# Expert weights dealt to the partitions in runs of 8 KB, activations turned by strided columns

**Profiler page.** One profiled execution on the slowest core, in us unless ns is written; L12 is line 12 of the kernel. 1 busy time (PEld: TensorE's weight loads), 2 busy tenths in 40 slices (PEclk: granted clock), 3 DMA queues, 4 the chain that ended last, 5 costly groups with the idle time before them and its releaser, 6 DMA issues.

```text
span 1622.4 us, 19459 instructions
## 1 busy us (share of the span) xinstructions
PE 1372.0 (85%) x7575; PEld 890.3 (55%) x7575; DVE 698.7 (43%) x1381; ACT 439.7 (27%) x951; POOL 127.2 (8%) x157
## 2 busy tenths in 40 slices
PE   3999999998899489899189999999988966989970
PEld 2766765566677344444067676556666743444430
DVE  3542476764312622222537136676541253322227
ACT  2331124553212212112023211355431140221210
POOL 1000002101000010000210000030110001000001
PEclk9999988899899689999689899799999987999995
DMA  7250020311160159998623112030236004999954
GB/s 192 64 169 27 14 53 23 101 61 71 69 217 0 66 196 344 340 305 286 199 33 80 38 27 40 22 115 1 79 117 217 30 14 163 304 338 335 330 190 171
DMA packets 192156, 220.73 MB, mean 136 GB/s; under 512 B 48008, under 2 KB 164184, under 8 KB 189880
## 3 DMA queue, kind: packets, MB, share of 16 engines
q1 hardware_dynamic: 172632, 147.53, 30.4%
q0 software_dynamic: 12336, 49.82, 8.7%
q10 hardware_dynamic: 7088, 22.02, 3.6%
HBM read 187.48 MB, written 31.83 MB: 135 GB/s over the span
## 4 chain that ended last, share of the span: by engine, by line
PE 66%; DMA 13%; DVE 8%; ACT 4%; issue 3%; SPq 1%; DVEq 1%; ACTq 1%; PEldq 1%; POOL 0%; POOLq 0%; PEld 0%
PE ps L524 15%; DMA over<-in_moe_w_up 10%; PE ps L1031 8%; PE ps L960 8%; PE ps L480 7%; PE ps L1047 3%; PE ps L799 2%; PE ps L581 2%; PE ps L917 2%; SPq L2323 1%; DVE zT L2184 1%; PE ps L841 1%; PE ps L887 1%; DVE over L1565 1%; PE ps L494 1%
## 5 line engine op out<-in xcount | busy, mean ns | idle before, releaser
L1159 ACT ACTIVATE over<-ps 128x512 f32<-128x512 f32 (+11 forms) x390 | 186.5, 508 | 419.0 <-PE ps L524 138.6
L1031 PE MATMUL ps<-over 128*128 128x512 f32 x512 | 235.4, 615 | 25.0 <-DMA over<-in_moe_w_up 23.2
L524 PE MATMUL ps<-xT,wslot 128*128 128x296 f32 x960 | 249.4, 418 | 0.0
L524 PEld LDWEIGHTS ps<-xT,wslot 128*128 128x128 f32 x960 | 182.1, 193 | 55.5 <-issue 2.6
L480 PE MATMUL ps<-const,over 128*128 128x128 f32 (+4 forms) x984 | 149.1, 283 | 41.0 <-DMA over<-x_rows,fetch 10.7
L1031 PEld LDWEIGHTS ps<-over 128*128 128x128 f32 x512 | 97.8, 196 | 142.4 <-issue 114.6
L480 PEld LDWEIGHTS ps<-const,over 128*128 128x128 f32 (+4 forms) x984 | 115.0, 141 | 89.8 <-issue 37.8
L2128 DVE TENSOR_SCALAR over<-over 128x256 f32<-128x256 f32 x33 | 9.7, 294 | 273.8 <-ACT over L1457 266.3
L1544 DVE COPY over<-ps 128x512 f32<-128x512 f32 (+5 forms) x134 | 68.6, 521 | 124.3 <-PE ps L524 67.3
L1047 PE MATMUL ps<-over 128*128 128x512 f32 x256 | 115.5, 594 | 1.3 <-issue 0.7
L960 PE MATMUL ps<-mix,over 128*128 128x296 f32 x320 | 83.0, 413 | 0.0
(11 more groups left out here) (384 smaller groups left out, 1812.8 us busy)
## 6 DMA issues: line engine op xcount, KB each, us to landing
over<-in_moe_w_gate SPq DMA_DIRECT2D x33, 1024.0 KB, 9.8
over<-in_moe_w_up SPq DMA_DIRECT2D x33, 1024.0 KB, 12.2
over<-in_moe_w_down SPq DMA_DIRECT2D x33, 1024.0 KB, 6.0
y_rows<-over ACTq DMA_DIRECT2D x33, 512.0 KB, 7.2
wslot<-in_w_in SPq DMA_DIRECT2D x30, 512.0 KB, 5.1
over<-in_w_out SPq DMA_DIRECT2D x10, 512.0 KB, 6.9
y_rows<-lnr ACTq DMA_DIRECT2D x2, 2304.0 KB, 15.1
x_rows<-zT SPq DMA_DIRECT2D x2, 2048.0 KB, 6.9
```

The lines of the kernel that those rows point to most:

```text
L524: i = mm(b[:, 0:HALF], wslot[:, j % NSLOT, k, :], xT[:, k, SH[h]], start=(k == 0), stop=(k == KD - 1))
L1031: i = mm(b, xgT[:, e % 2, k, :], wgu[:, e % 2, k, :], start=(k == 0), stop=(k == KD - 1))
L1159: rel(f_(dst, src, ACT.Copy), key, "A")
```

**Timings so far.**

| | before |
|---|---|
| median of 3 runs | 1628.19 us (1623.65 to 1629.01) |
| the profiled execution | 1624.2 us, span 1622.4 us |
| TensorE matmul busy | 1372.0 us (85%) |
| VectorE / ScalarE busy | 698.7 us / 439.7 us |
| the chain that ended last | PE 66%, DMA 13%, DVE 8%, ACT 4% |
| 580 to 790 us (experts of layer 0) | matmul busy 181.80 of 210.00 us, DMA engines 0.89 busy, 292 GB/s |
| mean granted TensorE clock | 0.921 |

**Reference program.**

```python
def moe(x, router_w, router_bias, w_gate, w_up, w_down):
    ...
    hg = jnp.einsum('nd,edf->nef', xt, w_gate)
    hu = jnp.einsum('nd,edf->nef', xt, w_up)
    hh = jax.nn.silu(hg) * hu * w[:, :, None].astype(x.dtype)
    return jnp.einsum('nef,efd->nd', hh, w_down).reshape(B, T, D)
```

**Modification.** Feature 8p+k, not 128k+p, now lies on partition p in step k of gate and up; expert unit 2p+j, not 128j+p, lies on partition p in step j of down. So each partition reads one run of 8 KB of DRAM for each of gate, up and down. Gate and up lie one behind the other in SBUF, and no longer interleaved by step. The transposes of `xg` read every 8th column, those of `hh` every 2nd.

```diff
-        wgu = moe.get(2, KD, 2 * F)
+        wgu = moe.get(2, 2, KD, F)
...
+                def interleaved(rows, n):
+
+                    return rows.rearrange("p (c k) -> p k c", k=n)
...
-                            i = tr(b[:, k * P:(k + 1) * P], xg[:, e % 3, (4 * x + k) * P:(4 * x + k + 1) * P], P)
+                            i = tr(b[:, k * P:(k + 1) * P], interleaved(xg[:, e % 3, :], KD)[:, 4 * x + k, :], P)
...
-                        i = mm(b, xgT[:, e % 2, k, :], wgu[:, e % 2, k, :], start=(k == 0), stop=(k == KD - 1))
+                        i = mm(b, xgT[:, e % 2, k, :], wgu[:, e % 2, :, k, :], start=(k == 0), stop=(k == KD - 1))
...
-                        i = tr(b[:, f * P:(f + 1) * P], hh[:, e % 2, f * P:(f + 1) * P], P)
+                        i = tr(b[:, f * P:(f + 1) * P], interleaved(hh[:, e % 2, :], 2)[:, f, :], P)
...
-                        ld(wgu[:, e % 2, :, x * F:(x + 1) * F], I[nm][l, e].rearrange("(k p) f -> p k f", p=P), f"wgu{e % 2}")
+                        ld(wgu[:, e % 2, x, :, :], I[nm][l, e].rearrange("(p k) f -> p k f", p=P), f"wgu{e % 2}")
...
-                    ld(wdn[:, e % 2, :, :], I["moe_w_down"][l, e].rearrange("(k p) d -> p k d", p=P), f"wdn{e % 2}")
+                    ld(wdn[:, e % 2, :, :], I["moe_w_down"][l, e].rearrange("(p k) d -> p k d", p=P), f"wdn{e % 2}")
```

More of the change, by code:

```diff
@@ L1061, in turn_first_over @@
                         for c in range(KD):
-                            tr(b[c // 4][:, (c % 4) * P:(c % 4 + 1) * P], xg[:, 1, c * P:(c + 1) * P], P)
+                            tr(b[c // 4][:, (c % 4) * P:(c % 4 + 1) * P], interleaved(xg[:, 1, :], KD)[:, c, :], P)
                     first_over(b)
@@ L1071, in up_first_over @@
                         for c in range(KD):
-                            mm(b, xgT[:, 0, c, :], wgu[:, 0, c, :], start=(c == 0), stop=(c == KD - 1))
+                            mm(b, xgT[:, 0, c, :], wgu[:, 0, :, c, :], start=(c == 0), stop=(c == KD - 1))
                     first_over([b])
@@ L1079, in down_first_over @@
                         for f in range(2):
-                            tr(b[:, f * P:(f + 1) * P], hh[:, 0, f * P:(f + 1) * P], P)
+                            tr(b[:, f * P:(f + 1) * P], interleaved(hh[:, 0, :], 2)[:, f, :], P)
                     first_over([b])
@@ L1113, in overflow @@
                         for c in range(KD):
-                            i = tr(ps[:, c // 4, (c % 4) * P:(c % 4 + 1) * P], xg[:, 1, c * P:(c + 1) * P], P)
+                            i = tr(ps[:, c // 4, (c % 4) * P:(c % 4 + 1) * P], interleaved(xg[:, 1, :], KD)[:, c, :], P)
                         i.then_inc(S(f"over_x_turned_{l}"), 1)
@@ L1119, in overflow @@
                         for c in range(KD):
-                            i = mm(ps[:, 2, :], xgT[:, 0, c, :], wgu[:, 0, c, :], start=(c == 0), stop=(c == KD - 1))
+                            i = mm(ps[:, 2, :], xgT[:, 0, c, :], wgu[:, 0, :, c, :], start=(c == 0), stop=(c == KD - 1))
                         i.then_inc(S(f"over_up_{l}"), 1)
@@ L1123, in overflow @@
                         for f in range(2):
-                            i = tr(ps[:, 3, f * P:(f + 1) * P], hh[:, 0, f * P:(f + 1) * P], P)
+                            i = tr(ps[:, 3, f * P:(f + 1) * P], interleaved(hh[:, 0, :], 2)[:, f, :], P)
                         i.then_inc(S(f"over_h_turned_{l}"), 1)
@@ L2452, in load_overflow @@
                     for x, nm in enumerate(("moe_w_gate", "moe_w_up")):
-                        ld(wgu[:, 0, :, x * F:(x + 1) * F], I[nm][l][bass.ds(e, 1)].rearrange("a (k p) f -> p (a k) f", p=P), f"over_wgu_{l}")
+                        ld(wgu[:, 0, x, :, :], I[nm][l][bass.ds(e, 1)].rearrange("a (p k) f -> p (a k) f", p=P), f"over_wgu_{l}")
                     if k == 0:
                         sp.wait_ge(filled, index[("dn", l, E - 2, 1)] + 1)
-                    ld(wdn[:, 0, :, :], I["moe_w_down"][l][bass.ds(e, 1)].rearrange("a (k p) d -> p (a k) d", p=P), f"over_wdn_{l}")
+                    ld(wdn[:, 0, :, :], I["moe_w_down"][l][bass.ds(e, 1)].rearrange("a (p k) d -> p (a k) d", p=P), f"over_wdn_{l}")
                 sp.wait_ge(S("overflow_known"), l + 1)
```

**After the run.** Change in run time: -1.1%.

| | before | after |
|---|---|---|
| median | 1629.43 us (6 runs) | 1614.46 us (6 runs, 1607.19 to 1619.89) |
| ratio | | 0.9894, 95% interval 0.985 to 0.9939 |
| the profiled execution | 1624.2 us, span 1622.4 us | 1617.0 us, span 1615.2 us |
| TensorE waits for weights, both layers | 23.2 us, 18 times | 13.4 us, 14 times |
| matmul busy | 1372.0 us | 1375.8 us |

The kernel is 1.1% faster, by 15 us, with an interval of 10 to 24 us. The same bytes move in a third fewer packets. Every line of the matmuls is moved down by four: L1031 is now L1035, L1047 is L1051.

A forecast was written before the change was run, and what follows sets the result against it. The prediction took TensorE and the weight loads as nearly in balance in the expert stretches, with weight waits mostly on the path. It summed 1628 - 20 + 3 = 1611 us, range 1600 to 1629 us.

The forecast's parts named there:

- saving of 1.8 us for an expert's 3 MB: Weight loads: with 8 KB runs an expert's 3 MB cost about 1.8 us less, against waits averaging 1.3 us.
- Nearly all waits fall away, 20 us: TensorE's weight waits in the two layers' experts, 23.2 us, lie nearly all on the path; 20 us fall away.
- The strided transposes hide, 3 us allowed: Experts' transposes: a doubled weight load mostly hides under the identity's stream; 0.01 us for each of about 330, 3 us.
- The rival forecast: Experts' transposes: strided weight loads stick out by 0.11 us each, adding 36 us, 1644 us; slower by over 0.3%: 0.14.

**Why the prediction was right.**

The main cause of the 15 us is the size of the gate and up packets. With gate and up alone dealt in runs of 8 KB the kernel took 1610.55 us against 1628.66 us, and with the down weights alone 1629.64 us. In 8 KB packets the same bytes cost less of the DMA engines' time (layer 0: 57.2% and not 66.3% for 46.14 MB), the up weights of layer 0 landed 10.8 us and not 12.2 us after issue, and TensorE's waits for them fell in the profiles from 23.2 to 13.4 us.

What was dealt anew is the packet size and, with it, the order of DRAM addresses; no run changed one without the other. One number speaks for the size: where only one row of 1 KB of each partition's up weights was loaded, and so packets 8 KB apart, a packet of 1 KB still took 46 ns (22.3 bytes per ns), against 49 ns before (20.7 bytes per ns). With gate and up alone dealt in runs of 8 KB, their packets of 8 KB took 316 ns (25.9 bytes per ns). A down packet took 215 ns with 4 KB before and 418 ns with 8 KB where only down was dealt anew, 19.1 and 19.6 bytes per ns.

The forecast was 1611 us, 20 us of waits less and 3 us of strided transposes more; 1614.46 us were measured. Its direction and mechanism held, and both terms were sized too large. That the total came so close is in part luck: fewer waits fell away than forecast, but a wait costs more than its length, and the transposes cost nothing.

- **Gate and up carry the gain, down does not.** The forecast took packet size from the queues: 19.8 bytes per ns and engine where most packets have 1 KB, 25.1 in 4 KB stores. After, the queue with the weights reached 22.9, a little below the 25.1. Its saving of 1.8 us for an expert's 3 MB doesn't follow from its own rates, which give 2.1 us (9.9 and 7.8 us); the measured rates give 1.3 us (9.9 and 8.6), and the up weights of layer 0 landed 1.4 us earlier. The rate of 4 KB stores was no guide to 4 KB loads: the down packets moved 19.1 bytes per ns with 4 KB and 19.6 with 8 KB, so the gain is in gate and up alone. The Trainium skill, "DMA: Bandwidth & Descriptors", section "Specifications", puts the smallest transfer for line rate at 512 B. Here the measurement decides otherwise: with mostly 1 KB packets the queue moved some 14% less per engine time than with 8 KB (19.8 against 22.9 bytes per ns).
- **Nearly all waits fall away, 20 us.** This term was too large. The profiled execution of after kept 13.4 of 23.2 us of waits: layer 0 fell from 12.9 to 3.2 us, layer 1 stayed at 10.3 us. There the DMA engines' time fell as well (63.6 to 55.3% from 1330 to 1575 us, 49.61 MB in both), but the up weights landed as late as before, 12.1 and 12.4 us after issue, and the down weights later, 7.9 and not 6.0 us. With the two layers' weights exchanged an execution had 1.0 us of waits in all and took 1604.0 us, so that the full 20 us can be had, but not in every execution (that kernel's ten took 1604.0 to 1623.4 us). In four profiled kernels with gate and up in 8 KB packets, the up weights landed after 10.6 to 10.8 us in layer 0 and after 10.8, 11.2, 12.4 and 12.8 us in layer 1. What makes the landing late isn't settled: the address alone doesn't fit, nor does the stage alone, since with the addresses exchanged neither layer was slow, and one profile for each kernel can't tell it from chance.
- **A wait costs more than its length.** The forecast priced it at its length. With seven eighths of the up weights not loaded from the third expert of each layer on, the waits went from 23.2 to 0.6 us, and the time by 28.5 us (1627.94 to 1599.42). In the profiles the two stretches of the experts, from a layer's first turn to its last down matmul (in layer 1 to the wait for the overflow count), became 15.5 and 13.0 us shorter (204.3 to 188.9 us, 202.6 to 189.6). After a wait the 16 up matmuls of an expert take 7.13 us on the chain and 6.87 us without one, 4.4 us for 17 waits. After the longest wait, 3.4 us, they took 8.83 us, 1.7 us more, because the granted clock fell. So the sum is 22.6 + 4.4 + 1.7 = 28.7 us, against 28.5 us in the stretches. For the change itself the waits and their 0.26 us give 9.8 + 4 x 0.26 = 10.8 us, and the clock fell after the longest wait in either kernel. Measured in the stretches were 9.9 and 0.2 us, together 10.1, at the low end of the 10 to 24 us between the medians. Of this 0.8 us is no gain from waits: the up matmuls of the first two experts of layer 0 took 16.5 and not 17.3 us. The profiled executions differ by only 7.2 us, because 2.9 us went the other way outside the expert stretches, where nothing is changed. The waits that were left in the profiled execution of after are worth the rest down to 1599 us: 12.8 + 13 x 0.26 + 1.7 = 17.9 us, against 18.0 us between the two profiled executions (1617.0 and 1599.0).
- **The strided transposes hide, 3 us allowed.** They cost nothing that can be measured. With strided turns and the old dealing the kernel took 1625.04 us (ratio 0.9981, 0.9954 to 1.0008), and with contiguous turns and the new dealing 1615.94 us against 1614.46 us. A strided weight load takes 188 ns and not 141, but eight turns take 1.04 us in both kernels: the loads run beside the matmuls and did not set their pace. Where TensorE first had to wait for the data, the two turns of h took 0.51 us and not 0.44, once in each layer. The rival forecast, a load that sticks out by 0.11 us and 1644 us in all, asked for a load several times as long; it became a third longer.

**What to carry to other kernels.**

Where loads and TensorE are nearly in balance, price the loads by packet size from the queue lines, but count only the waits that the engine really has, and expect the landing to vary, so that some waits stay. A wait of TensorE can cost more than its length, so look at the matmuls behind it too. The strided read was free here on the weight load of a transpose, beside the matmuls before it. Deal anew only the weights with small pieces: here rows that were 4 KB long gained nothing from 8 KB.

**What the runs showed of the hardware.**

A strided load of 128x128 float32 weights for a transpose took about the same at both strides that were run: 188 ns at 32 bytes (x) and 190 to 200 ns at 8 bytes (h), against 141 ns contiguous. In the kernel with the down weights alone changed, h is turned with the stride and x without, weight loads of the transposes only (start us, us):

```profile
647.12 0.19 PEld L480 LDWEIGHTS ps<-const,over 128*128 128x128 f32 x1 [0.24 <-DVEq L1544]
647.54 0.20 PEld L480 LDWEIGHTS ps<-const,over 128*128 128x128 f32 x1 [0.23 <-issue]
654.21 0.14 PEld L480 LDWEIGHTS ps<-const,over 128*128 128x128 f32 x1 [0.24 <-issue]
654.64 0.79 PEld L480 LDWEIGHTS ps<-const,over 128*128 128x128 f32 x7 [0.29 <-issue]
```

The Trainium skill, "SBUF — State Buffer", section "Door 1: The DMA port swizzle", has lines of 16 bytes in SBUF, asks for at least two hits in a line and puts the free stride at four float32 values. By that the turns of h, every second value, should load as fast as contiguous ones; here they took as long as the turns of x, which touch a new line with every value, and the measurement decides.

The granted clock fell behind a long wait. In the kernel before TensorE stood idle for 3.39 us until 687.31 us, at a granted clock of 1.00; it started again, and about 1 us later the clock was at 0.50, the lower of its two levels (1.2 and not 2.4 GHz), for some 3.5 us. The up matmuls in three stretches (from:to, us, matmul busy, weight loads busy, granted clock, DMA share, GB/s):

```profile
683.00:687.00 4.00, 0.00 (x0) 0.00 (x0) 1.00 1.08 381
689.00:690.00 1.00, 1.00 (x3) 0.42 (x2) 0.50 0.99 393
692.00:693.00 1.00, 1.00 (x4) 0.41 (x3) 1.00 1.09 380
```

The 16 matmuls took 8.83 us and not 7.13. In the kernel after the same followed the wait of 2.5 us before 657.19 us. In the kernels with the layers' weights exchanged and with up mostly not loaded, whose longest waits for weights were 0.4 and 0.6 us, no up matmuls behind such a wait took 8.83 us.

The stores of `y_rows`, which nothing changed (512 KB in 4 KB packets), landed later when gate and up beside them came in 8 KB packets: 8.6 to 8.7 us after issue in layer 0 and 8.6 to 9.1 us in layer 1, against 7.2 to 7.3 us beside 1 KB packets. Only the last store of a stage stands on the chain, for 3 to 4 us in both kernels.
